# Gate/up of two SwiGLU layers: 16 of 22 unit pairs by seven products of block sums in place of eight

## The edit

Six pairs (12 units) of each layer are made as before. The other 16 pairs are each made as a 2 x 2 block product: the inputs are cut into two blocks of 512, the outputs into gate and up, the tokens into two halves of 260. Plainly that is 8 block products; the new class `Pairs` makes 7 (P1 to P7) from sums of weight blocks and sums of token blocks. A block product is 4 chunks x 3 parts = 12 matmuls of 260 columns, so a pair has 84 in place of 96.

- **Tokens.** The normed input is made anew (DVE, `norm`), four sums T1 to T4 (DVE, `mix`), and high part and rest of seven blocks, beside the plain units; those of B21 and B22 behind the last plain unit, since they overwrite the plain input.
- **Weights.** SP loads a pair as one tile of 1 MB. Of each pair DVE makes the first sum (two blocks at once, `add_first`, 1024 columns), GpSimd the second and the third (`add_second`, 2 x 512 columns, the third from the second). ACT cuts four high parts (512, 1024, 1024, 1024 columns), DVE subtracts four rests (`left`). That is done one pair ahead of TensorE.
- **Results.** Where one product goes into two outputs, ACT copies a PSUM bank into another (`carry`, three a pair) and TensorE adds to it there; the fifth product is copied to SBUF and added by DVE (`combine_up`, `combine_gate`). ACT takes two silus, DVE makes the two products gate x up (`make_second`, `make_first`) as raw fp32.
- **Down's input.** High part and rest are no longer made by GpSimd unit by unit; at the end ACT and DVE cut the whole 22 x 520 columns in six parts (`hidden_cut`, `hidden_left`), beside the last pair and the first down tiles.
- TensorE waits for all four plain results to be out of PSUM ahead of the first product, and for the last `combine_gate` ahead of the first down tile.

The core of the diff:

```diff
+PLAIN = 12
+FIRST_PAIR, LAST_PAIR = PLAIN // 2, FF - 1
...
-            at = i * 4 + 2 * m
-            eng.tensor_tensor(hi, a_t[:, m, :], g_t[:, m, :], ALU.mult).then_inc(made, 1)
...
-            eng.tensor_tensor(lo, g_t[:, m, :], hi.bitcast(F32), ALU.subtract).then_inc(used[m], 1)
+            u = i * 2 + m
+            eng.tensor_tensor(raw[:, u * T:(u + 1) * T], a_t[:, m, :], g_t[:, m, :], ALU.mult).then_inc(used[m], 1)
...
+    def add_second(self, eng, p):
+        S, A = self.sum[p][0], self.pair[p][0]
+        eng.wait_ge(self.sums, self.n(p, 3, 1))
+        eng.tensor_tensor(S[:, 2 * HP:3 * HP], S[:, 0:HP], A[:, 2 * HP:3 * HP], ALU.add).then_inc(self.sums, 1)
+        eng.wait_ge(self.sums, self.n(p, 3, 2))
+        eng.tensor_tensor(S[:, 3 * HP:4 * HP], S[:, 2 * HP:3 * HP], A[:, 3 * HP:4 * HP], ALU.add).then_inc(self.sums, 1)
...
+    def pairs_scalar(self, act, cut):
...
+        for p in range(FIRST_PAIR, LAST_PAIR):
...
+            q.high_gate(act, p + 1)
+            q.high_pair(act, p + 1)
+            if p > FIRST_PAIR:
+                q.carry(act, p, 1)
+            q.gate0(act, p)
+            q.high_sum(act, p + 1, 0)
+            q.carry_fifth(act, p)
+            q.high_sum(act, p + 1, 1)
+            q.carry(act, p, 2)
+            q.carry(act, p + 1, 0)
+            q.gate1_silu(act, p)
...
+    def pairs_vector(self, dve, cut):
...
+        for p in range(FIRST_PAIR, LAST_PAIR):
+            q.add_first(dve, p + 1)
+            if p > FIRST_PAIR:
+                q.make_second(dve, p - 1)
+                q.make_first(dve, p - 1)
+            q.left(dve, p + 1, 0)
+            q.left(dve, p + 1, 1)
+            q.left(dve, p + 1, 2)
+            q.combine_up(dve, p)
+            q.left(dve, p + 1, 3)
+            q.combine_gate(dve, p)
...
+        order = [(p, x) for p in range(FIRST_PAIR, FF) for x in ("P6", "P2", "P5", "P7", "P1+", "P3", "P4")]
...
+    def run(self, pe):
+        for p, x in self.order:
...
+            pe.wait_ge(self.rest, self.n(p, 4, weight + 1))
...
+            if x in ("P6", "P7", "P4"):
+                pe.wait_ge(self.carried, self.carry_count(p, {"P6": 0, "P7": 1, "P4": THIRD}[x]))
...
+        for j in range(RING):
+            pe.wait_ge(c.psum_free[j], freed[j] + self.base_down)
+        self.pairs.run(pe)
         for n in range(2 * RING):
+            if n == 0:
+                pe.wait_ge(self.pairs.combined, 2 * (FF - FIRST_PAIR))
```

More of the change, by code:

```diff
@@ L103, in __init__, with place @@
         self.freed = [1] * RING
+def place(nc, ctx, name, shape, dtype):
+    at = -(-nc.sbuf_base // 32) * 32
+    t = ctx.enter_context(nc.sbuf_tensor(name, shape, dtype))
+    twin = nc.alloc_sbuf_tensor_at(f"{name}_twin", shape, F32R if dtype == F32 else F32, offset=at)
+    return t, twin
 def pairs(ap):
@@ L710, in rounds @@
     def rounds(self, eng, cut):
[L712 to L715, removed]
-                self.used(eng, 8 + n)
[L717 to L734, removed]
+        pairs, act, dve = self.pairs, eng is self.c.nc.scalar, eng is self.c.nc.vector
@@ new lines, in rounds, with beside_vector @@
+        for n in range(PLAIN):
+            if n == 1:
+                self.used(eng, 8)
+                cut(4, 0)
+            if n >= 3 and n + 2 < PLAIN:
+                self.used(eng, 8 + n)
+                cut(n + 2, n % 2)
+            self.evac(eng, self.ps, n % RING, n // RING, self.ready)
+            (self.beside_scalar if act else self.beside_vector)(eng, n)
+    def beside_vector(self, dve, n):
+        pairs = self.pairs
+        if n == 2:
+            for k in range(HK):
+                pairs.norm(dve, k)
+        if n == 3:
+            for k in range(HK, KC):
+                pairs.norm(dve, k)
+        if n == 4:
+            pairs.mix(dve, "T1")
+            pairs.mix(dve, "T3")
+        if n == 5:
+            pairs.mix(dve, "T2")
+            pairs.mix(dve, "T4")
+        if n in (6, 7, 8):
+            for x in {6: ("B11", "T1"), 7: ("T3", "T2"), 8: ("T4",)}[n]:
+                pairs.token_left(dve, x)
+        if n == 9:
+            pairs.add_first(dve, FIRST_PAIR)
+            pairs.left(dve, FIRST_PAIR, 0)
+        if n == 10:
+            pairs.add_second(dve, FIRST_PAIR)
+            for x in (1, 2, 3):
+                pairs.left(dve, FIRST_PAIR, x)
@@ L841, in scalar, with first_down @@
         base = (self.base_down - 2) * RING
-        for n in range(self.DOWN + 2):
+        def first_down(n):
+            if n == 0:
+                self.pairs.done(act, LAST_PAIR - 1, "P4")
+            cut(base + n, n, kcs=SUBK)
+        self.pairs_scalar(act, first_down)
+        for n in range(2, self.DOWN + 2):
             if n < self.DOWN or self.nxt is not None:
@@ L942, in vector @@
         base = (self.base_down - 2) * RING
-        for n in range(self.DOWN + 2):
+        self.pairs_vector(dve, lambda n: cut(base + n, n, kcs=SUBK))
+        for n in range(2, self.DOWN + 2):
             if n < self.DOWN or self.nxt is not None:
@@ L1012, in gpsimd @@
         self.evac(pool, self.ps, None, 0, self.ready)
-        for n in range(2 * RING):
+        for n in range(PLAIN):
             self.evac(pool, self.ps, n % RING, n // RING, self.ready)
-        with pool.Fori(2, self.ROUNDS) as i:
-            for s in range(RING):
-                self.evac(pool, self.ps, s, i, self.ready)
+        for p in range(FIRST_PAIR + 1, FF):
+            self.pairs.add_second(pool, p)
         pool.wait_ge(mid.summed, 2)
```

361 lines of the change are left out of this document (317 added, 44 removed).

## The computation

```
def swiglu(x, w_gu, w_down):                 # x: 520 x 1024, w_gu: 1024 x 5632, w_down: 2816 x 1024
    a, g = jnp.split(x @ w_gu, 2, axis=-1)   # 2816 columns of gate, 2816 of up
    return (jax.nn.silu(a) * g) @ w_down
# layer: x += rms_norm(mixer(rms_norm(x)));  x += rms_norm(swiglu(rms_norm(x)))
```

## Where the time went without the edit

| | us |
|---|---|
| median of 3 runs | 1626.03 |
| lowest, highest | 1620.49, 1632.16 |
| the profiled execution | 1629.62 |
| its span, first to last instruction | 1628.0 |
| mean granted clock, share of full speed | 0.979 |

### Profiler output for the unedited kernel

One profiled execution on the slowest core, in us unless ns is written; L12 is line 12 of the kernel. 1 busy time (PEld: TensorE's weight loads), 2 busy tenths in 40 slices (PEclk: granted clock), 3 DMA queues, 4 the chain that ended last, 5 costly groups with the idle time before them and its releaser, 6 DMA issues. The chain is left out here.

```text
span 1628.0 us, 38811 instructions
## 1 busy us (share of the span) xinstructions
PE 1551.2 (95%) x15770; PEld 1455.6 (89%) x15770; DVE 808.5 (50%) x1353; ACT 566.0 (35%) x1068; POOL 568.9 (35%) x519
## 2 busy tenths in 40 slices
PE   8999979999899999999998999999799999999996
PEld 7999856666799999999997889989799999999996
DVE  6332047677565434342267567776546434343145
ACT  4111035666543222222244333334444222222242
POOL 0002317877243444442033334342033444343013
PEclk9999889999999999999999999999899999999998
DMA  8887998775521222233342324243231222233342
GB/s 287 271 260 265 358 368 278 252 254 202 182 79 53 91 90 90 90 106 106 107 162 79 119 66 152 84 155 95 91 105 39 91 90 90 90 97 114 99 160 89
DMA packets 88834, 238.40 MB, mean 146 GB/s; under 512 B 18509, under 2 KB 21247, under 8 KB 87377
## 3 DMA queue, kind: packets, MB, share of 16 engines
q1 hardware_dynamic: 82240, 220.23, 40.3%
q0 software_dynamic: 3552, 11.55, 1.9%
q10 hardware_dynamic: 2898, 4.61, 0.9%
HBM read 217.81 MB, written 23.77 MB: 148 GB/s over the span
## 5 line engine op out<-in xcount | busy, mean ns | idle before, releaser
L893 DVE TENSOR_TENSOR layer_w_lo<-ring,layer_w_hi 128x1024 fp32r<-128x1024 f32 (+1 forms) x136 | 222.9, 1639 | 256.3 <-ACT layer_w_hi L772 256.3
L1044 PE MATMUL layer_ps<-layer_x_hi,layer_w_hi 128*128 128x260 f32 x1312 | 268.5, 284 | 3.9 <-DVE layer_x_lo L615 3.9
L1044 PE MATMUL layer_ps<-layer_x_hi,layer_w_lo 128*128 128x260 f32 x1312 | 267.3, 283 | 0.0
L1044 PE MATMUL layer_ps<-layer_x_lo,layer_w_hi 128*128 128x260 f32 x1312 | 266.9, 283 | 0.0
L772 ACT ACTIVATE layer_w_hi<-ring 128x1024 fp32r<-128x1024 f32 (+1 forms) x136 | 158.7, 1168 | 210.0 <-PE layer_ps L1044 210.0
L1044 PE MATMUL layer_ps<-layer_h_lo,layer_w_hi 128*128 128x260 f32 x960 | 217.1, 286 | 9.0 <-DVE layer_h_lo L902 9.0
L1044 PEld LDWEIGHTS layer_ps<-layer_x_hi,layer_w_hi 128*128 128x128 f32 x1312 | 203.7, 189 | 5.6 <-issue 3.0
L1044 PEld LDWEIGHTS layer_ps<-layer_x_hi,layer_w_lo 128*128 128x128 f32 x1312 | 203.7, 189 | 0.0
L1044 PEld LDWEIGHTS layer_ps<-layer_x_lo,layer_w_hi 128*128 128x128 f32 x1312 | 203.1, 188 | 0.2
L1044 PE MATMUL layer_ps<-layer_h_hi,layer_w_hi 128*128 128x260 f32 x704 | 172.6, 286 | 3.1 <-DVE layer_w_lo L893 2.9
L1044 PE MATMUL layer_ps<-layer_h_hi,layer_w_lo 128*128 128x260 f32 x704 | 170.2, 282 | 0.0
(11 more groups left out here) (346 smaller groups left out, 2878.6 us busy)
## 6 DMA issues: line engine op xcount, KB each, us to landing
ring<-in_w_gu SPq DMA_DIRECT2D x88, 512.0 KB, 3.4
ring<-in_w_down SPq DMA_DIRECT2D x48, 704.0 KB, 4.0
ring<-in_hgrn_w_in SPq DMA_DIRECT2D x32, 512.0 KB, 5.7
arena<-in_cache_cmp SPq DMA_DIRECT2D x55, 256.0 KB, 5.4
ring<-in_nsa_w_in SPq DMA_DIRECT2D x21, 512.0 KB, 5.3
kv_slot<-in_slc_kv SPq DMA_DIRECT2D x32, 256.0 KB, 4.2
arena<-in_slc_kv SPq DMA_DIRECT2D x32, 256.0 KB, 4.2
X<-in_slc_kv SPq DMA_DIRECT2D x32, 256.0 KB, 3.7
```

Of the source, the lines that this page charges most:

```text
L893: dve.tensor_tensor(self.w_lo[slot][:, 0:kcs * P], c.ring[:, s, 0:kcs * P], self.w_hi[slot][:, 0:kcs * P].bitcast(F32), ALU.subtract).then ...
L1044: mm = pe.matmul(bank[:, h, 0:TH], wt[slot][:, a], xt[:, x, COLS[h]], start=start and part == 0, stop=stop and part == 2)
```

## A guess before measuring

TensorE was taken to bound gate/up: 46.1 us of matmuls removed less 10.6 us of holes gives -35.5 us, so 1591 us from the median of 1626.0. The forecast's own range was 1583 to 1600 us (64%), over all 1581 to 1614.

## Timing with the edit

| | before | after |
|---|---|---|
| median of 4 runs, us | 1627.18 | 1584.99 |
| lowest, highest | 1620.49, 1632.16 | 1579.69, 1592.13 |
| span of the profiled execution | 1628.0 | 1583.3 |
| gate/up and first eight down tiles, layer 1 | 305.64 | 286.34 |

A forecast was written before the change was run, and what follows sets the result against it.

The forecast's parts named there:

- DVE's and GpSimd's chain: Making the next pair's weights on DVE and GpSimd takes 9.0 to 9.6 us, within TensorE's 10.09 us frame.
- the sign that GpSimd's sums would stay near 1.3 us: Profile sign of a right forecast: GpSimd's 512-column weight sums in the pairs take near 1.3 us each.
- The pace and the matmuls removed: Gate/up on TensorE: 384 matmuls fewer at an unchanged 0.1201 us each, 46.1 us saved.
- Rival 3: Borders of 224 block products delay first matmuls after semaphore waits: 25 us at 0.11 each, total 1615 us; chance 10%.
- The frame: One pair in steady state: 84 matmuls, 10.09 us, set by TensorE with half a microsecond to spare.
- Rival 1: DVE and GpSimd chain slightly longer than the frame, 10.3 to 11.0 us: 1597 to 1618 us in total; chance 20%.
- Rival 2: Every wide DVE operation meets GpSimd and takes 2.12 us: frame 13.2 us, total 1684 us, slower; chance 6%.
- Holes, 5.3 us a layer: TensorE waits at the start, first frame and last frame of the pairs: 5.3 us a layer, 10.6 us in all.
- (a): Start of the pairs: TensorE waits until DVE has read the last plain result from PSUM, 0.9 us.
- (b): First frame: DVE and GpSimd need 12.5 us against TensorE's 11.5 for eight products, a hole of 1.0 us.
- (c): Last frame: P4 waits 1.6 us for ACT's carry; the first down tile waits 1.8 us for DVE's last combination.
- The clock: TensorE's granted clock stays near 1.00 over the last holes; at worst 1.8 us a layer lost.

The follow-up runs named there:

- fifth_twice: Changed kernel with the 12 matmuls of each pair's fifth product done twice, so 96 a pair again; 1635.34 us, ratio 1.0077 to the kernel before.
- one_more_sum: Changed kernel with DVE making the first sum of each pair twice; 1594.43 us, ratio 0.9792 to the kernel before.
- three_more_sums: Changed kernel with DVE making the first sum of each pair four times, each waiting for the one before; 1666.54 us, ratio 1.0240 to the kernel before.
- two_parts: Changed kernel whose block products leave out high weights x rest of the tokens, 56 matmuls a pair for 84; 1555.55 us, ratio 0.9570 to the kernel before.
- sums_on_vector: Changed kernel with the second and third weight sums made by DVE, not GpSimd; 1584.66 us, ratio 0.9762 to the kernel before.
- first_wait_late: last_pair_first, with TensorE's wait for the last plain result moved from ahead of the first product to ahead of the third; 1581.86 us, ratio 0.9719.
- last_pair_first: Changed kernel; in the last pair ACT's carry and silu and DVE's last combination go ahead of cuts and rest for down's input; 1580.79 us, ratio 0.9718.

## Looking back

### Why the prediction was right or wrong

The time, the bound engine and the places of the waits that came were as forecast. The steps that missed are the size of DVE's and GpSimd's chain, the size of the holes, one of which did not open, and the sign that GpSimd's sums would stay near 1.3 us.

- **The pace and the matmuls removed.** As forecast: 0.1205 us against 0.1201, so 384 matmuls are 46.3 us against 46.1; fifth_twice, which puts them back, adds 22.3 us a layer and covers the hole at the carry. Rival 3 has no place: 160.53 less 1332 x 0.1201 is 0.55 us over some 110 borders of products, 5 ns each.
- **The frame.** 10.10 against 10.09 us, set by TensorE. Rival 1 did not happen, and one_more_sum and three_more_sums show from where it would: the room on DVE is some 1.5 us, not half a microsecond.
- **DVE's and GpSimd's chain.** The term was too large: 8.6 us a round (two_parts, three_more_sums) against 9.0 to 9.64. The largest single part is the second product, which I had laid ahead of GpSimd's sums with 0.48 us. In the frame shown above it starts at 1348.46 and GpSimd at 1348.62, beside it; what is left of the 0.48 is some 0.1, by which GpSimd's first sum is stretched (1.41 for 1.29). For the other operations I had added durations as they are shown. In a queue without gaps the next operation starts before the one ahead is shown to end, 0.08 us earlier: 1.14 for 1.22, 0.34 for 0.42, 0.61 for 0.68. The Trainium skill (Perfetto Trace Analysis, Optimizing Scalar/DVE Operations) states that the write acknowledgement at the end of a profiled instruction lies beside the next instruction; the trace agrees, by those 0.08 us. GpSimd's two sums with the rest between them took 3.11 us (1348.62 to 1351.73) against 3.42.
- **Turns of DVE and GpSimd.** As in the earlier trace rows: the 512 rest, begun 0.52 us after GpSimd, ends 0.55 after it (0.68 alone, as in sums_on_vector), and GpSimd's next sum 1.15 after that (1.29 alone, in the first frame of two_parts), so each turn ends some 0.13 us sooner than the two times added. The rule of the Trainium skill that I had set against the change (SBUF — State Buffer, Who interferes with whom; it calls the shared ports an exclusive lock) holds here but for those 0.13 us: the 512 rest and GpSimd's sums do not run side by side. The sign that GpSimd's sums take near 1.3 us did not come: in a turn they show 1.41 and 1.62 us, and I had put them in with what they take alone. Rival 2 needed the wide operations to meet GpSimd; they did not, and stand at 1.22 to 1.23 us.
- **Holes, 5.3 us a layer.** They are 2.9 us of idle. Idle is counted from the shown end of a matmul; from start to start, less one step of 0.12, the three waits are 1.3, 0.7 and 1.4 us, 3.4 in all, and with the loss of pace the stretch lost 23.06 - 19.30 = 3.8. (a) 1.1 for 0.9, the semaphore after the read left out. (b) 0 for 1.0: from the end of the plain read to the fourth rest took 1274.30 to 1286.26, 11.96 us and not 12.5, as its operations are again shorter than added. And TensorE, which I had starting with the read's end, starts its eight products 0.39 us later (1274.69) and needs 11.63 us for them, to 12.02. So the rest was just in time; first_wait_late shows that the chain has no slack. (c) 0.55 for 1.6 and 1.25 for 1.8: ACT's cuts and carry take 8.2 us (1427.39 to 1435.61), not 8.8, and begin 0.4 us ahead of TensorE's P6; DVE's three operations behind the carry take 3.0 us (1435.64 to 1438.64), not 3.2. The place and the cause of (c) were as said; last_pair_first removes both.
- **The clock** stayed at 1.00 over the holes, with 25 matmuls in the five microseconds of the last two, as forecast from the earlier trace rows.
- **The sum.** -38.6 us in gate/up where -35.5 were forecast; the 3.1 us are the holes. From the median shown it would have been 1587.4; the 2.4 us to the measured median are within what differs outside the stretch. The 44.7 us between the two profiled spans flatter the change by 6: the recurrence took 259.2 us in the first profile of before and 250.5 in that of after. That part of the gain is luck.
- **Loads.** 1 MB landed in 4.8 us where I had put 5.4; neither matters, as each has a frame.

### What to carry to other kernels

Price a queue by the distance between starts, not by the durations shown, and look for the time to be won at the two ends of a steady stage, where long operations for the next stage queue ahead of short ones that the bound engine waits for: changing places gave 2.3 us a layer with no work removed. Before work is moved from DVE to GpSimd to relieve DVE, see whether both read SBUF at the same time; here DVE did the same sums in less time than it lost by waiting for them. A wait that is taken away at the head of a chain without slack only moves down it, and two wholes are compared by a stretch that repeats, not by spans whose other stages vary by more than the effect.

### What was not expected of the hardware

- GpSimd's 512-column sums take 1.41 and 1.62 us beside DVE, and DVE's 512-column rest 1.44 in place of 0.68.
- ACT's copy of 260 columns from PSUM into PSUM, which no row of before had, takes 0.37 to 0.40 us, as its copy out of PSUM (0.38 to 0.39).
- Over and after the 3.61 us without work in two_parts, with 8 and 19 matmuls in the first two of three windows of 5 us from 1400 us on, TensorE's granted clock was 0.78, 0.50 and 0.70 of 2.4 GHz (0.50 is its lower level, 1.2 GHz); holes of 0.55 and 1.25 us with 12 matmuls between left it at 1.00.
- The recurrence, with the same code in every kernel here, took between 249.1 and 259.2 us from profile to profile, and 259.2 and 251.2 in two profiles of the very same kernel, at a granted clock of 0.98 and 1.00.
